# GpSimd makes the low parts of the first sixteen score tables instead of ten in both expert layers

## The chip, the core and the metric

The kernel runs on one core of one Trainium2 chip. The metric is the device time of one execution in microseconds (us), as the median of the runs shown. The core's engines are TensorE (PE in the profile; PEld is its weight load), VectorE (DVE), ScalarE (ACT), GpSimd (POOL) and SyncE (SP), which only starts transfers here.

## What is computed

Two layers of a hybrid backbone over 384 tokens (128 context, 256 latent) of width 1024. Layer 0 mixes by differential attention and gated linear attention, layer 1 by a diagonal state-space scan. Each layer ends with the same kind of expert mixer, and the change lies in it. In the reference it is

```python
def peer_ffn(h, w_query, sub_keys, u_tab, v_tab):
    q = (h @ w_query).reshape(B, L, PEER_HEADS, 2, PEER_QDIM // 2)
    s = jnp.einsum('blhtd,htnd->blhtn', q, sub_keys).astype(F32)
    s1, i1 = lax.top_k(s[..., 0, :], PEER_TOPK)
    s2, i2 = lax.top_k(s[..., 1, :], PEER_TOPK)
    cand = (s1[..., :, None] + s2[..., None, :]).reshape(B, L, PEER_HEADS, PEER_TOPK * PEER_TOPK)
    ...
    top, pos = lax.top_k(cand, PEER_TOPK)
    idx = jnp.take_along_axis(cidx, pos, axis=-1)
    g = jax.nn.softmax(top, axis=-1).astype(h.dtype)
    ...
        act = jax.nn.gelu(jnp.einsum('td,tkd->tk', hx, u_tab[ix]))
        return jnp.einsum('tk,tkd->td', gx * act, v_tab[ix])
```

There are 8 heads, 128 x 128 experts, and each token takes the 16 best experts of each head.

## The kernel before

**Dense tables in place of gathers.** For most tokens the kernel does not fetch the chosen experts. `mix_experts` goes through all 128 blocks of 128 experts: it multiplies the tokens with a block of the table `u` (a "score table", 128 x 1024), takes the gelu, multiplies with gates that are zero for experts not chosen, and multiplies with the block of `v`. A few tokens (64 in layer 0, 128 in layer 1) are left out of this, and their experts are fetched row by row by GpSimd (`Fetch`, line 2306). So a score product has 320 columns in layer 0 and 256 in layer 1.

**Two parts of each operand.** Every matmul of a score table is done three times (lines 2034 to 2036): high part by high part, high by low, low by high. The table comes by DMA into `ur` (the trace calls it `pq_ur`), ScalarE writes its rounded high part into `uh` (lines 2148 and 2150), and the low part `ul` is the difference `ur` minus `uh`. All three have two buffers, one for even and one for odd tables. Which engine makes the low part depends on the table's number n:

- The 16 query blocks (J = 16) and the tables n < LOW: GpSimd, in two halves of 512 columns (line 2292), in a counted loop. Each half waits for its own half of `uh`, and TensorE's product waits for each half (`early`, line 2039).
- The tables from LOW on: VectorE, in one instruction of 1024 columns (`table_low`, line 2348, recorded under the helper's line 163). TensorE waits for the whole table (`late`, line 2050).

**Order on VectorE around the change** (from line 2332). For each of the 16 query blocks it searches the 16 best of 128 scores (lines 2318 to 2329). It then builds the 50 candidate sums for each head, searches their 16 best and finds their places (lines 2358 to 2377). Then come the decoding steps, which turn places into expert numbers: comparisons and products over 128 x 6144 fp16 elements (lines 2392, 2405, 2421), sums that halve the tile three times (2398) and end in line 2401, and one subtraction (2426). Each of them waits until the one before has completed (`st.settle()`). Each `tensor_tensor` in them reads both inputs from SBUF. Between them `fill()` puts one `table_low`, seven calls in all, and six of them find a table to do:

```python
between = iter(range(LOW, FIRST))
def fill():
    n = next(between, None)
    if n is not None:
        table_low(n, n % 2)
```

After the last of them VectorE writes the experts' index for the fetched tokens (2435), the softmax's denominators (2438 to 2442) and the gates (2444), which raises `picked`. Then it makes table 16 and, once TensorE has transposed what was picked (line 2093) and ScalarE has copied it (2226), table 17. The gate stage follows: for each chunk of 8 tokens four comparisons and products (lines 2501 to 2505), a pair of matmuls for each token on TensorE (2059, 2060), a copy by ScalarE (2184) and one table for each two or three chunks.

**Order on TensorE.** `early` for the tables below LOW, `late` from LOW to FIRST = 16, then the wait for `picked` and nine (layer 0) or six (layer 1) transposes, then tables 16 and 17, then gate matmuls and tables in turn, then the value stage, which takes most of the time.

**Order on ScalarE.** `early(n)` (2166) takes the gelu of table n - 1 (2164) and then makes the high part of table n + 1, which waits for the table's DMA and for TensorE's product n - 1. It writes two halves while n + 1 < LOW.

**Order on SyncE.** Before it loads table n into the buffer of table n - 2, it waits for that table's low part: on GpSimd's semaphore `ulow` in the counted loop (lines 1963 to 1966), and on VectorE's `ulow2` after it (1967 to 1979).

**Order on GpSimd.** The low parts up to the last one, and only then the index's wait (2294) and the fetches.

Of the kernel before, what the change touches and what calls it, by code (L numbers as in the profile page):

```python
# [1663 lines left out]
NB = NKEYS  # L1664
CT = 8
HALF = P // 2
LOW = 10
FIRST, HOLD, TAIL = 16, 2, 4
GATED = FIRST + HOLD
ROWS_AHEAD = 2  # L1670
# [191 lines left out]
def mix_experts(nc, s, cx, d, layer, plan, hi, lo, acc, total, ahead):  # L1862
# [75 lines left out]
    with nc.Block() as block:  # L1938
        @block.sync
        def _(sp):  # L1940
            def table(block, b):
                src = d["peer_u"][layer, bass.ds(block, 1)]
                sp.dma_start(ur[:, b], src.rearrange("a p (k m) -> p (a k) m", k=KC)).then_inc(uload[b], 16)
# [5 lines left out]
            def gate(m):  # L1949
                src = gates_dram[0:plan.stored, :, m * EACH:(m + 1) * EACH, :]  # L1950
                sp.dma_start(gr[:, m % 2], src.rearrange("h p a c -> p h (a c)")).then_inc(gload[m % 2], 16)
# [10 lines left out]
            sp.dma_start(d["x_kept"], cx.x[:]).then_inc(xkept, 16)  # L1962
            with sp.Fori(0, (LOW + 2) // 2) as i:
                for b in range(2):
                    sp.wait_ge(ulow, i * 4 + 2 * (J + b) + 2)
                    table(i * 2 + b, b)
            for n in range(LOW + 2, RING + 2):
                if n == RING - 2:
# [3 lines left out]
                if n == RING:  # L1972
# [4 lines left out]
                    gate(1)  # L1977
                sp.wait_ge(ulow2, n - 2 - LOW + 1)
                table(n, n % 2)
# [5 lines left out]
            def slot(z):  # L1985
# [4 lines left out]
                if z.has(RING + 2):  # L1990
                    sp.wait_ge(ulow2, z.n + (RING - LOW + 1))
                    table(z.n + (RING + 2), b)
# [26 lines left out]
        def _(pe):  # L2019
            def product(m, b, low, base, whole=False, first=False):  # L2020

                pe.wait_ge(drained, m + 1)
                a = 0 if m < J else FROM
                o = bank[:, b, 0:T - a]
                for k in range(KC):
                    if k % (KC // 2) == 0:
                        if whole:
                            if k == 0:
                                pe.wait_ge(low, base)
                        else:  # L2030
                            pe.wait_ge(low, base + k // (KC // 2))
                    if first:
                        pe.wait_ge(nm.ready, k + 1)
                    pe.matmul(o, r32(uh[:, b, k]), r32(hi[:, k, a:T]), start=k == 0, stop=False)  # L2034
                    pe.matmul(o, r32(uh[:, b, k]), r32(lo[:, k, a:T]), start=False, stop=False)  # L2035
                    mm = pe.matmul(o, r32(ul[:, b, k]), r32(hi[:, k, a:T]), start=False, stop=k == KC - 1)  # L2036
                mm.then_inc(scored, 1)

            def early(m, b):
                product(m, b, ulow, m * 2 + 5)  # L2040

            def key_scores(j):
                pe.wait_ge(drained, j + 3)
                if j >= 2:
                    pe.wait_ge(kcopied, j - 1)
                for t in range(NT):
                    mm = pe.matmul(acc[:, j % 2, t * P:(t + 1) * P], q[:, j % 2, t * P:(t + 1) * P], keys[:, j, :], start=True, stop=True)
                mm.then_inc(keyed, 1)

            def late(n):  # L2050
                product(n + J, n % 2, ulow2, n - LOW + 1, whole=True)

# [30 lines left out]
            key_scores(J - 1)  # L2083
            for n in range(LOW):
                early(n + J, n % 2)
# [1213 lines left out]
```

## Time and profile before

| what | value |
|---|---|
| median of 3 runs | 2815.61 us |
| lowest and highest | 2810.28 and 2820.93 us |
| the profiled execution | 2813.3 us |
| its span, from the first to the last instruction | 2811.5 us |
| mean granted clock of TensorE | 0.954 of full |
| busy: PE, DVE, ACT, POOL | 2528.2, 2333.7, 1128.9, 649.1 us |

The span is one execution, seen by the profiler; 1.8 us of the profiled execution's time lie around it. Busy time counts instructions that run, matmuls with modelled ends. The decoding steps of layer 0 run from 464 to 504 us of the span, those of layer 1 from 1960 to 1999 us.

### The profile page before, as it was taken

To read this page: it belongs to the slowest core of one execution; us is meant where nothing else is said; L and a number is where in the kernel's file an instruction comes from. 1 tells how busy PE (TensorE), PEld (TensorE's weight loads), DVE (VectorE), ACT (ScalarE), POOL (GpSimd) and SP (SyncE) were. 2 spreads that over 40 slices of the span, in tenths; PEclk is the share of its full clock that TensorE was granted. 3 is DMA by queue.
4 is the path that set the end of the run, shared out by engine and by line. 5 is a ranking of instruction groups with operands and counts; after the bars stand their busy time and mean duration, and the time that the engine had idled before them with its cause. 6 is when DMAs were issued, how large, how long until landed. Compare 5 with 4: busy or idle time off the path is not lost. (4 is left out here: it accounts for less than half of the span.)

```text
span 2811.5 us, 43530 instructions
## 1 busy us (share of the span) xinstructions
PE 2528.2 (90%) x16029; PEld 2200.8 (78%) x16029; DVE 2333.7 (83%) x4678; ACT 1128.9 (40%) x1730; POOL 649.1 (23%) x486
## 2 busy tenths in 40 slices
PE   7986798788999999999898787988789999999986
PEld 3874698778899999998676776978778999999632
DVE  7877769995999999999878565558998999999876
ACT  3334344583333333333334322344474444444101
POOL 0000044001211112322110000035003555555542
PEclk9997899899999999999998898989899999999998
DMA  5730333469999999999874332324479999999995
GB/s 214 271 103 27 143 115 119 150 241 332 338 318 315 301 322 307 306 319 307 257 214 148 128 105 74 107 92 148 144 260 364 393 388 391 392 395 396 378 415 222
DMA packets 278134, 699.95 MB, mean 249 GB/s; under 512 B 105728, under 2 KB 120864, under 8 KB 271536
## 3 DMA queue, kind: packets, MB, share of 16 engines
q1 hardware_dynamic: 218112, 462.40, 47.1%
q0 software_dynamic: 55360, 201.38, 18.9%
q10 hardware_dynamic: 4464, 33.56, 3.0%
q8 instruction: 121, 1.98, 0.3%
q14 instruction: 77, 0.63, 0.1%
HBM read 636.69 MB, written 60.52 MB: 248 GB/s over the span
## 5 line engine op out<-in xcount | busy, mean ns | idle before, releaser
L2034 PE MATMUL pe_s<-hl_hi,pq_uh 128*128 128x320 f32 (+2 forms) x2304 | 713.3, 310 | 44.5 <-DVE pq_ul L163 22.9
L2035 PE MATMUL pe_s<-hl_lo,pq_uh 128*128 128x320 f32 (+2 forms) x2304 | 703.0, 305 | 0.0
L2036 PE MATMUL pe_s<-hl_hi,pq_ul 128*128 128x320 f32 (+2 forms) x2304 | 702.6, 305 | 0.0
L2130 PE MATMUL peer_acc<-val_vh,val_w 128*128 128x512 f32 x1744 | 505.1, 391 | 0.0
L2034 PEld LDWEIGHTS pe_s<-hl_hi,pq_uh 128*128 128x128 f32 x2304 | 446.5, 194 | 68.6 <-issue 40.5
L2035 PEld LDWEIGHTS pe_s<-hl_lo,pq_uh 128*128 128x128 f32 x2304 | 447.1, 194 | 8.5
L2036 PEld LDWEIGHTS pe_s<-hl_hi,pq_ul 128*128 128x128 f32 x2304 | 446.8, 194 | 0.0
L2306 POOL DMA_INDIRECT pe_frow<-in_peer_rows,pe_fidx x192 | 263.6, 1373 | 772.0 <-DVE pe_frow L2466 708.9
L2164 ACT ACTIVATE pe_A<-pe_s 128x320 f32<-128x320 f32 (+1 forms) x256 | 105.9, 414 | 735.0 <-PE pe_s L2036 734.1
L2130 PEld LDWEIGHTS peer_acc<-val_vh,val_w 128*128 128x128 f32 x1744 | 321.9, 188 | 62.9
L2306 POOL DMA_INDIRECT pe_frow<-in_peer_v,pe_fidx x192 | 260.8, 1358 | 465.0 <-DVE pe_fh L2482 255.0
L2292 POOL TENSOR_TENSOR pq_ul<-pq_ur,pq_uh 128x512 fp32r<-128x512 f32 x96 | 123.2, 1304 | 849.0 <-ACT pq_uh L2148 848.9
L163 DVE TENSOR_TENSOR pq_ul<-pq_ur,pq_uh 128x1024 fp32r<-128x1024 f32 x240 | 292.5, 1219 | 18.3 <-ACT pq_uh L2150 17.2
L2130 PE MATMUL peer_acc<-val_vl,val_w 128*128 128x512 f32 x872 | 269.3, 390 | 0.0
L2150 ACT ACTIVATE pq_uh<-pq_ur 128x1024 fp32r<-128x1024 f32 x236 | 248.1, 1051 | 32.6 <-DMA pq_ur<-in_peer_u 32.0
L163 DVE TENSOR_TENSOR val_vl<-val_vr,val_vh 128x1024 fp32r<-128x1024 f32 x174 | 212.9, 1223 | 37.9 <-ACT val_vh L2249 35.5
L2466 DVE SCALAR_TENSOR_TENSOR pe_frow<-pe_frow,pe_fh 128x1024 f32<-128x1024 f32 x192 | 228.7, 1219 | 6.5 <-DMA pe_frow<-in_peer_rows,pe_fidx 6.5
L2249 ACT ACTIVATE val_vh<-val_vr 128x1024 fp32r<-128x1024 f32 x174 | 183.5, 1054 | 79.8 <-DMA val_vr<-in_peer_v 46.4
L2130 PEld LDWEIGHTS peer_acc<-val_vl,val_w 128*128 128x128 f32 x872 | 164.0, 188 | 35.6
L2482 DVE SCALAR_TENSOR_TENSOR pe_fsum<-pe_frow,pe_fw,pe_fsum 128x1024 f32<-128x1024 f32 x94 | 120.4, 1281 | 29.5 <-DMA pe_frow<-in_peer_v,pe_fidx 29.4
L2522 DVE TENSOR_TENSOR pe_A<-pe_A,val_gr 128x320 f32<-128x320 f32 (+1 forms) x256 | 107.3, 419 | 44.9 <-DMA val_gr<-gates 44.7
L2184 ACT ACTIVATE gate_stg<-peer_acc 128x1024 f32<-128x1024 f32 x72 | 137.3, 2018 | 2.0 <-ACT gate_stg L2184 1.4
(502 smaller groups left out, 4245.9 us busy)
## 6 DMA issues: line engine op xcount, KB each, us to landing
pq_ur<-in_peer_u SPq DMA_DIRECT2D x256, 512.0 KB, 6.0
val_vr<-in_peer_v SPq DMA_DIRECT2D x192, 512.0 KB, 5.6
val_more_vr<-in_peer_v SPq DMA_DIRECT2D x64, 512.0 KB, 6.9
gates<-gate_stg ACTq DMA_DIRECT2D x29, 1024.0 KB, 6.7
val_mrow<-in_ada_rows SPq DMA_DIRECT2D x56, 512.0 KB, 6.5
val_gr<-gates SPq DMA_DIRECT2D x128, 160.0 KB, 5.5
pq_ur<-in_w_query SPq DMA_DIRECT2D x32, 512.0 KB, 3.5
s_wv<-val_out SPq DMA_DIRECT2D x24, 512.0 KB, 7.9
```

The source lines that it names most:

```text
L163: return nc.vector.tensor_tensor(r32(out), x, hi, ALU.subtract)
L2034: pe.matmul(o, r32(uh[:, b, k]), r32(hi[:, k, a:T]), start=k == 0, stop=False)
L2035: pe.matmul(o, r32(uh[:, b, k]), r32(lo[:, k, a:T]), start=False, stop=False)
L2036: mm = pe.matmul(o, r32(ul[:, b, k]), r32(hi[:, k, a:T]), start=False, stop=k == KC - 1)
L2130: mm = pe.matmul(acc[:, 2 * t + c, :], r32(lhs[:, b, w]), r32(rhs[:, b, c * 512:(c + 1) * 512]), start=False, stop=False, skip_group_check ...
L2150: nc.scalar.activation(r32(uh[:, b]), ur[:, b], copy).then_inc(uhigh2, 1)
L2184: nc.scalar.activation(out, src, copy, scale=1.0 / GATE_SCALE).then_inc(evacd, 1)
L2249: nc.scalar.activation(r32(vh[:, b]), loaded_value(n), copy).then_inc(vhigh, 1)
L2292: nc.gpsimd.tensor_tensor(r32(ul[:, b, h]), ur[:, b, h], uh[:, b, h], ALU.subtract).then_inc(ulow, 1)
L2306: nc.gpsimd.indirect_dma_start(ft.rows[:, b], None, table.rearrange("l a b m -> (l a b) m"), bass.IndirectOffsetOnAxis(ft.index[:, k:k + 1 ...
L2466: v.scalar_tensor_tensor(row, row, 1.0, ft.h[:], ALU.mult, ALU.mult, accum_out=ft.act[:, k:k + 1]).then_inc(ft.used, 1)
L2482: v.scalar_tensor_tensor(out, row, w, out, ALU.mult, ALU.add).then_inc(ft.used, 1)
```

## The change

One constant. `LOW` sets which tables GpSimd does; it is also read by the loops of SyncE, TensorE, ScalarE and VectorE described above.

```diff
--- before.py
+++ after.py
@@ -1664,7 +1664,7 @@
 NB = NKEYS
 CT = 8
 HALF = P // 2
-LOW = 10
+LOW = 16
 FIRST, HOLD, TAIL = 16, 2, 4
 GATED = FIRST + HOLD
 ROWS_AHEAD = 2
```

So in each of the two layers tables 10 to 15 are made by GpSimd in two halves each, and `between` is empty. ScalarE makes their high parts in two halves, SyncE waits for `ulow` up to table 17's load, and TensorE waits for the halves of tables 10 to 15 one by one.

## Rows read from the trace of the kernel before

**Rows 1.** The page: busy time and share of two engines, then a group of line 2292.
```profile
PE 2528.2 (90%) x16029; PEld 2200.8 (78%) x16029; DVE 2333.7 (83%) x4678; ACT 1128.9 (40%) x1730; POOL 649.1 (23%) x486
...
L2292 POOL TENSOR_TENSOR pq_ul<-pq_ur,pq_uh 128x512 fp32r<-128x512 f32 x96 | 123.2, 1304 | 849.0 <-ACT pq_uh L2148 848.9
```
**Rows 2.** Windows: window, length, busy PE, PEld, DVE, ACT, POOL, clock, DMA share, GB/s.
```profile
469.00:507.00 38.00, 24.69 (x147) 23.28 (x148) 37.28 (x30) 8.09 (x11) 0.71 (x1) 0.90 0.26 84
507.00:640.00 133.00, 109.37 (x1059) 105.14 (x1058) 121.02 (x182) 99.66 (x77) 3.67 (x4) 0.93 0.58 217
640.00:1650.00 1010.00, 954.67 (x5658) 845.17 (x5658) 863.06 (x1385) 370.94 (x600) 167.44 (x125) 0.98 0.82 274
1964.00:2002.00 38.00, 23.01 (x145) 21.70 (x146) 37.24 (x31) 7.71 (x11) 1.50 (x2) 0.81 0.25 85
2002.00:2180.00 178.00, 160.51 (x1407) 150.48 (x1407) 161.50 (x248) 116.31 (x120) 30.69 (x23) 0.96 0.77 290
```
**Rows 3.** Waits of TensorE, 464 to 509 us: total us, times, longest.
```profile
PE pe_s L2034 <- DVE pq_ul L163: 8.4, 6, 2.3
PE peer_acc L2093 <- DVE ret_pick L2444: 6.1, 1, 6.1
```
**Rows 4.** Timeline of VectorE, layer 0: start us, us, instruction.
```profile
464.36 4.35 DVE L2392 TENSOR_TENSOR dec_ge<-ret_posd,g_decode 128x6144 f16<-128x6144 f16 x1
468.75 1.23 DVE L163 TENSOR_TENSOR pq_ul<-pq_ur,pq_uh 128x1024 fp32r<-128x1024 f32 x1
469.89 3.35 DVE L2405 TENSOR_TENSOR dec_pr<-dec_ge,ret_dx 128x6144 f16<-128x6144 f16 x1
...
491.73 3.36 DVE L2392 TENSOR_TENSOR dec_ge<-ret_bd,g_decode 128x6144 f16<-128x6144 f16 x1
495.12 1.23 DVE L163 TENSOR_TENSOR pq_ul<-pq_ur,pq_uh 128x1024 fp32r<-128x1024 f32 x1
...
505.78 0.56 DVE L2444 TENSOR_TENSOR ret_pick<-ret_ex,ret_den 128x384 f32<-128x384 f32 x1
```
**Rows 5.** Timeline of VectorE, layer 1, where the decoding steps begin.
```profile
1958.64 1.20 DVE L2379 CAST ret_posd<-ret_pos 128x768 f16<-128x768 uint32 x1
1959.87 4.33 DVE L2392 TENSOR_TENSOR dec_ge<-ret_posd,g_decode 128x6144 f16<-128x6144 f16 x1
1964.24 1.23 DVE L163 TENSOR_TENSOR pq_ul<-pq_ur,pq_uh 128x1024 fp32r<-128x1024 f32 x1
```
**Rows 6.** Timeline of GpSimd, layer 1: the two halves of table 9's low part.
```profile
1958.16 1.26 POOL L2292 TENSOR_TENSOR pq_ul<-pq_ur,pq_uh 128x512 fp32r<-128x512 f32 x1 [2.12 <-ACT pq_uh L2148]
1959.38 1.61 POOL L2292 TENSOR_TENSOR pq_ul<-pq_ur,pq_uh 128x512 fp32r<-128x512 f32 x1
```
**Rows 7.** Timeline: line 2369 in layer 0, a GpSimd half beside it, line 2369 in layer 1.
```profile
449.08 1.71 DVE L2369 TENSOR_TENSOR ret_dx<-ret_ixf 128x720 f16<-128x720 f16 x1
```
```profile
449.05 1.30 POOL L2292 TENSOR_TENSOR pq_ul<-pq_ur,pq_uh 128x512 fp32r<-128x512 f32 x1
```
```profile
1945.99 0.57 DVE L2369 TENSOR_TENSOR ret_dx<-ret_ixf 128x720 f16<-128x720 f16 x1
```
**Rows 8.** Lines of VectorE, 464 to 507 us: busy us, mean ns, idle before.
```profile
L2398 DVE TENSOR_TENSOR dec_pr<-dec_pr 128x3072 f16<-128x3072 f16 (+2 forms) x9 | 11.1, 1231 | 0.2
L163 DVE TENSOR_TENSOR pq_ul<-pq_ur,pq_uh 128x1024 fp32r<-128x1024 f32 x7 | 8.6, 1224 | 0.2
```
**Rows 9.** Timeline of ScalarE, layer 0: gelus of tables 5 and 6, high part of table 10.
```profile
453.16 0.44 ACT L2164 ACTIVATE pe_A<-pe_s 128x320 f32<-128x320 f32 x1 [2.04 <-PE pe_s L2036]
...
456.68 0.44 ACT L2164 ACTIVATE pe_A<-pe_s 128x320 f32<-128x320 f32 x1 [1.60 <-PE pe_s L2036]
...
464.17 1.06 ACT L2150 ACTIVATE pq_uh<-pq_ur 128x1024 fp32r<-128x1024 f32 x1
```
**Rows 10.** DMA issues, 464 to 500 us: count, size, median us to landing.
```profile
pq_ur<-in_peer_u SPq DMA_DIRECT2D x7, 512.0 KB, 3.5
```

## The prediction

> **What bounds the kernel now.** I read the page first: TensorE and VectorE share the load, GpSimd is busy for under a quarter of the span [rows 1]. So a step given to GpSimd looks free, and the question is only what it does to the two others. The windows then say who leads around the change [rows 2]. While the places are decoded (469 to 507 us in layer 0, 1964 to 2002 us in layer 1) VectorE is busy for 37.3 and 37.2 of 38 us, TensorE for 24.7 and 23.0. In the gate stage of layer 0 (507 to 640 us) VectorE still has 121 of 133 us against 109. Only after it does TensorE lead, with 955 of 1010 us. In the decoding TensorE waits twice over: 8.4 us in six pieces for low parts, and 6.1 us in one piece for the picked gates [rows 3]. The first kind is harmless: whatever TensorE saves on tables 10 to 15 it waits longer for the gates, because they stand behind those tables in its order. All that follows hangs on the end of line 2444. It ends at 505.78 + 0.56 = 506.34 us in layer 0 [rows 4]. **The change is worth what it moves this moment, in each layer.** Nothing behind it absorbs a shift: TensorE's, VectorE's and ScalarE's next work all start from it, and their work after it stays the same.
>
> **What is taken away.** Six of the seven low parts that VectorE makes between 464 and 507 us [rows 8] go (table 16 stays). Each takes 1.23 us, but the next step starts 469.89 - 468.75 = 1.14 us after it starts [rows 4], so 1.14 us is what it holds up. 6 x 1.14 = 6.84 us a layer, 13.7 us in both: the whole gain that can be had.
>
> **What is added.** Twelve halves a layer on GpSimd, at a mean of 1.304 us [rows 1], 15.6 us in all. GpSimd has nothing else then; its fetches need the index, which VectorE writes just before the gates. Taken alone, that is hidden. But these halves would now run beside the decoding steps, and the trace shows once in each layer what that does. The same step (line 2392, same shape) takes 3.36 us at 491.73 with GpSimd idle, and 4.35 us at 464.36 and 4.33 us at 1959.87 [rows 4, 5]. In layer 1 the whole sequence can be read [rows 5, 6]. GpSimd's first half runs from 1958.16 to 1959.42. VectorE's cast starts within it and ends at 1959.84. GpSimd's second half starts at 1959.38 and takes 1.61 us instead of some 1.27: it stood until the cast was done, then ran 1.15 us to 1960.99. The step of line 2392 starts at 1959.87 and ends at 1964.20, which is 3.21 us after that half's end. So the two engines **take turns**: each waits for the instruction of the other. A second pair agrees: line 2369 takes 0.57 us alone and 1.71 us where a half of 1.30 us began just before it [rows 7].
>
> The Trainium skill (SBUF — State Buffer, Who interferes with whom) says the same of a VectorE instruction with two SBUF inputs against a GpSimd instruction that reads SBUF: the port they share is held for the full instruction, and the other blocks. By that rule, all of a half's length falls on VectorE; I price this as a rival below. It speaks against this change.
>
> **Price of a half.** From the rows it is less than the half's length, since the waiting step has already started up. At 464.36 the next start comes 468.75 - 464.36 = 4.39 us later, against 495.12 - 491.73 = 3.39 us alone [rows 4]: 1.00 us. In layer 1 1964.24 - 1959.87 = 4.37 us [rows 5]: 0.98 us. The other pair gives 1.71 - 0.57 = 1.14 us, in a case where the half had not waited first [rows 7]. I take 0.99, as the first two are the pattern that would repeat: GpSimd waits for a long step, gets the turn in the gap of 0.03 us behind it (495.12 - 491.73 - 3.36), and the next step waits. Bounds: 0 (a half that falls where VectorE reads one input) and 1.14.
>
> **How many halves pay.** In each layer 18 two-input steps lie between line 2392's first and line 2401's last: two of 2392, two of 2405, one of 2421, nine of 2398, three of 2401, one of 2426. The first already pays for table 9. Table 10's high part is ready at about 465.2 [rows 9], so its halves come into the second and third step, one each. From there I followed the schedule, with 3.39 us for each long step, 1.8, 1.0 and 0.9 us for the three sums (11.1 us for nine [rows 8]), 0.99 more where a half is taken, 3.5 us for a table to land [rows 10] after the low part two before it, and 3.5 us for a product (the gelus of tables 5 and 6 start 3.52 us apart, each as TensorE ends [rows 9]). Table 10's low part is then complete at about 474 us, table 11's at 479, 12's at 483, 13's at 490, 14's at 494 and 15's at 501. All twelve find a step to delay, and 15's product ends by about 505 us. I charge all twelve: 12 x 0.99 = 11.9 us. If half of them paid nothing, it would be 5.9 us.
>
> **Sum.** +11.9 - 6.84 = +5.0 us a layer, +10.1 us in both. The gates of layer 0 are then complete at about 511.4 us. TensorE is through with table 15 before that, so its wait for low parts does not reach the end, and the wait for the gates stays the one that counts. If that cover of some 6 us were gone, each us of a later low part would be a us of time.
>
> **Small edits, all costed at nothing.** ScalarE makes six more high parts in two halves: some 0.1 us each on an engine busy for 8.1 of 38 us [rows 2]. The load of table n + 2 waits for GpSimd's semaphore, and GpSimd's halves come up to 6 us later than VectorE's did (table 15's at 501 for 496). Tables 16 and 17 still land before the gates do. Behind the halves on GpSimd's queue stand the index copy and the fetches. They wait for line 2435, which VectorE reaches only about 2 us before the gates, after the last half. TensorE's clock: it waits longer for the gates in one piece, and is granted less than full speed (0.90 and 0.81 of it) in these stretches already [rows 2]. I put nothing on it; 1 us a layer either way would not surprise.
>
> Against its own profiled execution: 2813.3 + 10.1 = 2823.4 us. The median of the runs shown is 2.3 us above that execution, so I state 2815.6 + 10.1 = 2825.7 us. A measurement of this kernel tells about 0.5% (14.1 us) from no change, so this is "within 0.5%", on the slow side.
>
> **Rivals.**
> *The intended gain.* GpSimd's reads don't delay the fp16 steps in the long run, and the low parts come off VectorE for nothing: -13.7 us, 2801.9 us. For it: GpSimd is idle there. Against it: 4.33 and 4.35 against 3.36 us, twice out of two. It would lie just at the bound of 0.5%; half its chance is counted as faster. 0.10.
> *The whole instruction is charged.* Each half costs VectorE its 1.30 us: 15.6 - 6.84 = +8.8 us a layer, +17.6 us, 2833.2 us. This is what the skill's rule would make of it. For it: 1.14 in one row, and more where a step's start is lost too. Against it: 1.00 and 0.98. It decides from 1.16 us a half on, where both layers together pass 14.1 us. 0.17, slower.
> *GpSimd gets no turn.* VectorE's steps follow each other within 0.03 us, and GpSimd stands until the decoding is over. VectorE is then done 6.84 us sooner, at 499.5, but six products stand before TensorE's transposes: from about 500 us 6 x 3.5 = 21 us, so that the gates are picked up at 521 instead of 506.3, +15 us. In layer 1 a product has 256 columns for 320, so 2.8 us by proportion: six take 17 us, the gain of 6.84 is off again, and some 0.5 us go before the first, +11 us. Together +26 us, 2841 us. For it: a half took 1.61 us, so GpSimd does stand. Against it: it got its turn after one short cast. 0.07, slower.
> *The change doesn't act.* LOW is read by all five loops, so I see no way to it; no chance of its own.
>
> **Numbers.** Forecast 0.66, the gain 0.10, the full charge 0.17, no turn 0.07. Faster 0.05, within 0.5% 0.66 + 0.05 = 0.71, slower 0.24. Range: down to half the halves free (5.9 - 6.84 = -0.9 a layer, 2813.8 us) and 6 us for scatter between medians, as the runs shown lie 5 us to either side; up to the full charge with 2 us: 2808 to 2835 us. It leaves out the gain and the missing turn, 0.17.
>
> **What would show it.** In the profile after: line 163 makes six fewer low parts in each decoding stretch. Steps of lines 2392, 2405 and 2421 at 4.3 us instead of 3.36, sums about 1 us longer, and halves of line 2292 that last up to 4.6 us. The gates of line 2444 end at about 511 us and some 5 us later in layer 1 beside its own start. TensorE's longest wait is still for line 2444. Wrong, if the 6144-element steps stay at 3.36 us while GpSimd works, if line 2444 comes earlier than 506, or if TensorE's wait is for line 2292 up to the transposes.

## The result and the profile after

The changed kernel took 2822.78 us in the median of 9 runs, and the kernel before 2812.47 us in 9 runs beside them. The ratio is 1.0033, with a 95% interval of 1.0017 to 1.0049: a small loss of some 9 us (the two medians differ by 10.3 us), inside the 0.5% that the prediction called no change. It had said +10.1 us on 2815.6.

One thing ahead of the prediction has to be put right. `fill()` is called eight times in a layer, not seven: the eighth call stands behind line 2435. Six calls find a table, as stated, and nothing hangs on the number here; it matters for the fourth experiment below.

The first view is the page of the kernel after: the busy times, and the group of GpSimd's halves.

```profile
PE 2540.3 (90%) x16029; PEld 2210.0 (78%) x16029; DVE 2344.0 (83%) x4666; ACT 1131.0 (40%) x1742; POOL 723.4 (26%) x510
...
L2292 POOL TENSOR_TENSOR pq_ul<-pq_ur,pq_uh 128x512 fp32r<-128x512 f32 x120 | 188.7, 1596 | 852.4 <-ACT pq_uh L2148 852.1
```

VectorE has twelve instructions fewer (4666 for 4678) and is busy 10 us longer. GpSimd has 24 halves more, and all 120 now last 1.60 us in the mean, not 1.30 [rows 1]. A shift of work from one engine to the other that makes both busier is the sign to look for.

The second view is the timeline of VectorE after, in layer 0 (start us, us, instruction); `...` stands for the last sums and the short steps from line 2433 to 2442.

```profile
464.29 4.33 DVE L2392 TENSOR_TENSOR dec_ge<-ret_posd,g_decode 128x6144 f16<-128x6144 f16 x1
468.66 4.30 DVE L2405 TENSOR_TENSOR dec_pr<-dec_ge,ret_dx 128x6144 f16<-128x6144 f16 x1
473.00 6.67 DVE L2398 TENSOR_TENSOR dec_pr<-dec_pr 128x3072 f16<-128x3072 f16 x3
479.70 1.88 DVE L2401 TENSOR_TENSOR ret_pick<-dec_pr 128x384 f32<-128x384 f16 x1
481.62 4.36 DVE L2421 TENSOR_TENSOR dec_pr<-dec_ge,g_decode 128x6144 f16<-128x6144 f16 x1
486.01 6.70 DVE L2398 TENSOR_TENSOR dec_pr<-dec_pr 128x3072 f16<-128x3072 f16 x3
492.75 1.97 DVE L2401 TENSOR_TENSOR ret_row<-dec_pr 128x384 f16<-128x384 f16 x1
494.75 1.95 DVE L2426 TENSOR_TENSOR ret_bd<-ret_posd,ret_row 128x768 f16<-128x768 f16 x1
496.73 4.34 DVE L2392 TENSOR_TENSOR dec_ge<-ret_bd,g_decode 128x6144 f16<-128x6144 f16 x1
501.10 3.36 DVE L2405 TENSOR_TENSOR dec_pr<-dec_ge,ret_dx 128x6144 f16<-128x6144 f16 x1
504.49 3.63 DVE L2398 TENSOR_TENSOR dec_pr<-dec_pr 128x3072 f16<-128x3072 f16 x3
...
510.63 0.56 DVE L2444 TENSOR_TENSOR ret_pick<-ret_ex,ret_den 128x384 f32<-128x384 f32 x1
```

Every step up to 501 us is about one microsecond longer than its twin further down: 4.30 against 3.36 us for line 2405, 6.67 and 6.70 us against 3.63 for the three sums. From 501.10 on, when GpSimd is through, all are back at their old lengths. The gates are complete at 510.63 + 0.56 = 511.19 us. From line 2392's first start to this end is 46.9 us ("the stretch" from here on); before it was 506.34 - 464.36 = 42.0 us [rows 4].

The third view is the timeline of GpSimd after, layer 0. The first two rows are single halves; in the others the view merges halves that follow each other.

```profile
465.44 4.30 POOL L2292 TENSOR_TENSOR pq_ul<-pq_ur,pq_uh 128x512 fp32r<-128x512 f32 x1
```
```profile
469.71 4.38 POOL L2292 TENSOR_TENSOR pq_ul<-pq_ur,pq_uh 128x512 fp32r<-128x512 f32 x1
```
```profile
462.55 20.21 POOL L2292 TENSOR_TENSOR pq_ul<-pq_ur,pq_uh 128x512 fp32r<-128x512 f32 x8 [2.16 <-ACT pq_uh L2148]
483.35 10.51 POOL L2292 TENSOR_TENSOR pq_ul<-pq_ur,pq_uh 128x512 fp32r<-128x512 f32 x4 [0.59 <-ACT pq_uh L2148]
494.31 3.54 POOL L2292 TENSOR_TENSOR pq_ul<-pq_ur,pq_uh 128x512 fp32r<-128x512 f32 x2 [0.44 <-ACT pq_uh L2148]
```

The half that starts at 469.71 ends at 474.09. It stood until line 2405 ended (468.66 + 4.30 = 472.96) and then ran 1.13 us, while the first sum stood. That is the turn-taking of [rows 5, 6], now twelve times in a row. Table 12's low part is complete at 482.8 us (483 by the prediction's schedule), table 14's at 493.9 (494), and table 15's at 497.9 (501).

The fourth view is the waits of TensorE after, 464 to 520 us (total, times, longest).

```profile
PE peer_acc L2093 <- DVE ret_pick L2444: 11.3, 1, 11.3
PE pe_s L2034 <- POOL pq_ul L2292: 6.2, 4, 2.4
```

TensorE waits 11.3 us for the gates where it waited 6.1 [rows 3]: 5.2 us more. Its waits for low parts are shorter than before (6.2 for 8.4 us), and that brings nothing, as they lie ahead of the same wait.

In layer 1 the stretch is 47.8 us, for 41.85 before (from 1959.87 [rows 5] to the end of line 2444 at 2001.16 + 0.56 us). VectorE's timeline there shows why it is longer than in layer 0:

```profile
1961.08 0.56 DVE L2379 CAST ret_posd<-ret_pos 128x768 f16<-128x768 uint32 x1
1961.67 4.30 DVE L2392 TENSOR_TENSOR dec_ge<-ret_posd,g_decode 128x6144 f16<-128x6144 f16 x1
...
1993.78 4.40 DVE L2392 TENSOR_TENSOR dec_ge<-ret_bd,g_decode 128x6144 f16<-128x6144 f16 x1
1998.21 4.30 DVE L2405 TENSOR_TENSOR dec_pr<-dec_ge,ret_dx 128x6144 f16<-128x6144 f16 x1
```

The cast went first this time (0.56 us, for 1.20 [rows 5]), so both halves of table 9 came into the stretch, and thirteen more turns were paid in place of twelve. The cast starts 0.48 us after the half in layer 1 before (1958.64 for 1958.16) and 0.07 us ahead of it after, so which of the two comes first hangs on some tenths of a us.

### The profile page after: what moved, and what is told of

It reads as the page before. It is cut to its first block and busy times, and to the rows that moved or that the text cites. A ratio compares the mean times of both kernels' runs of the same rounds, so it can differ in the third digit from the quotient of the medians.

```text
span 2819.7 us, 43632 instructions
## 1 busy us (share of the span) xinstructions
PE 2540.3 (90%) x16029; PEld 2210.0 (78%) x16029; DVE 2344.0 (83%) x4666; ACT 1131.0 (40%) x1742; POOL 723.4 (26%) x510
## 3 DMA queue, kind: packets, MB, share of 16 engines
q8 instruction: 121, 1.98, 0.3%
## 5 line engine op out<-in xcount | busy, mean ns | idle before, releaser
L2292 POOL TENSOR_TENSOR pq_ul<-pq_ur,pq_uh 128x512 fp32r<-128x512 f32 x120 | 188.7, 1596 | 852.4 <-ACT pq_uh L2148 852.1
L2306 POOL DMA_INDIRECT pe_frow<-in_peer_v,pe_fidx x192 | 267.6, 1394 | 454.0 <-DVE pe_fh L2482 249.8
L163 DVE TENSOR_TENSOR pq_ul<-pq_ur,pq_uh 128x1024 fp32r<-128x1024 f32 x228 | 278.6, 1223 | 18.2 <-ACT pq_uh L2150 16.3
L2150 ACT ACTIVATE pq_uh<-pq_ur 128x1024 fp32r<-128x1024 f32 x224 | 235.5, 1051 | 31.5 <-DMA pq_ur<-in_peer_u 31.5
```

The costliest lines, as they stand in the source:

```text
L163: return nc.vector.tensor_tensor(r32(out), x, hi, ALU.subtract)
L2150: nc.scalar.activation(r32(uh[:, b]), ur[:, b], copy).then_inc(uhigh2, 1)
L2292: nc.gpsimd.tensor_tensor(r32(ul[:, b, h]), ur[:, b, h], uh[:, b, h], ALU.subtract).then_inc(ulow, 1)
L2306: nc.gpsimd.indirect_dma_start(ft.rows[:, b], None, table.rearrange("l a b m -> (l a b) m"), bass.IndirectOffsetOnAxis(ft.index[:, k:k + 1 ...
```

## The experiments

The stretch is used as the measure throughout, since it can be read to 0.1 us in one profile, and the total time only to several. Each stretch comes from one profiled execution.

**1. The same places, nothing read.** GpSimd writes zeros in place of the subtraction for tables 10 to 15.

```diff
-            with pool.Fori(1, (J + LOW) // 2) as i:
+            with pool.Fori(1, (J + 10) // 2) as i:
...
+            for m in range(J + 10, J + LOW):
+                for a, h in enumerate(HALVES):
+                    pool.wait_ge(uhigh, 2 * m + a + 1)
+                    nc.gpsimd.memset(ul[:, m % 2, h].bitcast(F32), 0.0).then_inc(ulow, 1)
```

> The kernel after, but for tables 10 to 15 GpSimd fills the low part with zeros (a memset, which reads nothing from SBUF), in the same halves behind the same waits; the low parts of these six tables are left out of the sum. Theory (turns at a shared read): VectorE's 6144-element steps of lines 2392, 2405 and 2421 are back at 3.36 us from the second on, and from the start of the first step of line 2392 to the end of line 2444 it takes 42.0 - 6.84 = 35.1 us in layer 0 and about the same in layer 1 (after the change: 46.9 and 47.8); ratio to before 1 - 13.7/2813 = 0.995. Rival (any GpSimd instruction in these steps holds VectorE up, read or not): steps stay near 4.3 us, the stretch some 42 to 47 us, ratio 1.000 to 1.003. Rival (the loss comes from ScalarE's halves or from TensorE's clock, not from VectorE's steps): the stretch gets shorter but the ratio stays at 1.003.

Measured: ratio 0.9958 (0.9944 to 0.9972, 5 runs, 2802.55 us against 2814.89), stretch 36.7 us in layer 0 and 35.3 us in layer 1. VectorE's timeline, layer 0 (its lines lie four further down, so 2409 is 2405 and 2396 is 2392):

```profile
467.41 4.30 DVE L2409 TENSOR_TENSOR dec_pr<-dec_ge,ret_dx 128x6144 f16<-128x6144 f16 x1
471.74 4.06 DVE L2402 TENSOR_TENSOR dec_pr<-dec_pr 128x3072 f16<-128x3072 f16 x3
475.83 1.00 DVE L2405 TENSOR_TENSOR ret_pick<-dec_pr 128x384 f32<-128x384 f16 x1
476.87 3.36 DVE L2425 TENSOR_TENSOR dec_pr<-dec_ge,g_decode 128x6144 f16<-128x6144 f16 x1
```

and GpSimd's:

```profile
468.44 0.99 POOL L2296 MEMSET pq_ul<- 128x512 f32 x2
472.83 1.05 POOL L2296 MEMSET pq_ul<- 128x512 f32 x2 [3.41 <-ACT pq_uh L2148]
```

The 4.30 us is table 9's second half, as in layer 1 above. Where GpSimd only writes, the long steps are at their old 3.36 us. The three sums take 4.06 us for 3.72 before, and the writes do not explain it. The two memsets beside them lie mostly beside the first sum, which keeps its length (1.76 us for 1.75), and end at 473.88 us; the third sum is longest, and GpSimd does nothing then. In the kernel before, one of the third sums is long too, with GpSimd idle, where others take 0.85 us (experiment 1, then before):

```profile
474.65 1.15 DVE L2402 TENSOR_TENSOR dec_pr<-dec_pr 128x768 f16<-128x768 f16 x1
```
```profile
487.63 1.05 DVE L2398 TENSOR_TENSOR dec_pr<-dec_pr 128x768 f16<-128x768 f16 x1
```

What makes these sums longer is not shown. So it is GpSimd's reads that VectorE stands for, and the intended gain exists: it is what the change would have brought without them. The Trainium skill (SBUF — State Buffer, Who interferes with whom) has a VectorE instruction with two SBUF inputs contend with GpSimd instructions that read SBUF, and not with those that only write. These rows agree: 3.36 us beside a memset, 4.30 us beside a half.

**2. The removal alone.** The kernel before; VectorE subtracts one column where it made tables 10 to 15.

```diff
-                    table_low(n, n % 2)
+                    dve.wait_ge(uhigh2, n - LOW + 1)
+                    lo_part(nc, ul[:, n % 2, 0, 0:1], ur[:, n % 2, 0, 0:1], uh[:, n % 2, 0, 0:1]).then_inc(ulow2, 1)
```

> The kernel before, with only the removal done: where VectorE made the low parts of tables 10 to 15 between its decoding steps it now subtracts one column, so the low parts of these tables are left out but for that column. Theory: each took 1.14 us off the way to the gates less some 0.1 us for the small instruction: the stretch from line 2392's first start to line 2444's end is 42.0 - 6.8 + 0.6 = 35.7 us in both layers, and the ratio to before is 1 - 12.5/2813 = 0.9955. Rival (the shift of the gates is absorbed behind them): stretch 35.7 us too, but ratio 0.998 to 1.000.

Measured: ratio 0.9957 (0.9944 to 0.9970, 5 runs), close to the 0.9955 expected, and the rival is excluded. The stretch came out as expected in one layer only. In the profiled execution layer 0's stretch ran from 463.75 to 499.14 us, 35.4 us, but layer 1's took 41.4 us. One row of VectorE's timeline holds the difference:

```profile
1965.45 0.16 DVE L163 TENSOR_TENSOR pq_ul<-pq_ur,pq_uh 128x1 fp32r<-128x1 f32 x1 [6.00 <-ACT pq_uh L2150]
```

Here too both of table 9's halves fell into the steps and were done only at 1960.6 us. Table 11's load waits for table 9's low part, whose buffer it takes, and ended at 1964.3; ScalarE's high part came behind it, and VectorE, in order, stood for the high part. This 6 us wait was not foreseen by either theory. By the stretches this execution should gain only 7.1 us, and the runs gained 12.1 (8.4 to 15.8). It was the slowest of the five (2805.85 us, the others 2800.53 to 2804.14); whether the wait was there in the others no trace shows.

**3. The addition alone.** The kernel before; behind table 9 GpSimd subtracts twelve more halves of data that nobody uses.

```diff
+    extra = s.sem("extra")
...
+            for k in range(12):
+                if k >= 6:
+                    pool.wait_ge(extra, k - 5)
+                nc.gpsimd.tensor_tensor(ft.rows[:, k % 6 // 2, k % 2 * 512:(k % 2 + 1) * 512].rearrange("p (a n) -> p a n", a=4),
+                                        hi[:, 0:4, 0:P], hi[:, 4:8, 0:P], ALU.subtract).then_inc(extra, 1)
+            pool.wait_ge(extra, 12)
```

> The kernel before, with only the addition: VectorE makes all its low parts as before, and GpSimd subtracts twelve more halves of 512 columns of data that nobody needs, back to back behind table 9's, in each layer. Theory (turns, 0.99 us each): the stretch from line 2392's first start to line 2444's end grows by 12 x 0.99 = 11.9 us to 53.9 us, the added halves last 2 to 4.6 us each where they meet a long step, and the ratio to before is 1 + 23.8/2813 = 1.0085. Rival (each half charges its whole 1.30 us): 57.6 us and 1.011. Rival (no contention in the long run, GpSimd idle time is free): 42 to 43 us and 1.000.

Measured: ratio 1.0084 (1.0067 to 1.0102, 6 runs against 11), stretch 53.6 us in both layers, that is 11.6 and 11.7 us more than before for 12 halves: 0.97 us each. The full charge (57.6 us) is excluded. GpSimd's twelve halves together, and four rows of VectorE:

```profile
467.58 33.13 POOL L2297 TENSOR_TENSOR pe_frow<-hl_hi 128x512 f32<-128x512 f32 x12
```
```profile
470.86 2.18 DVE L163 TENSOR_TENSOR pq_ul<-pq_ur,pq_uh 128x1024 fp32r<-128x1024 f32 x1
472.96 4.43 DVE L2412 TENSOR_TENSOR dec_pr<-dec_ge,ret_dx 128x6144 f16<-128x6144 f16 x1
...
505.46 3.36 DVE L2399 TENSOR_TENSOR dec_ge<-ret_bd,g_decode 128x6144 f16<-128x6144 f16 x1
508.85 1.22 DVE L163 TENSOR_TENSOR pq_ul<-pq_ur,pq_uh 128x1024 fp32r<-128x1024 f32 x1
```

The data are other tiles, written elsewhere, and VectorE's fp32 low parts of 1024 columns pay as the fp16 steps do (2.18 for 1.22 us). It is neither the tile nor the type; what counts is that both engines read at the same time. Removal and addition together give -12.1 and +23.6 us, sum +11.5 us (0.0043 less than 1, 0.0084 more, on 2814.9 us); the change itself gave +9.3 with an interval of 4.8 to 13.8.

**4. Fewer tables.** LOW = 12 and LOW = 14, otherwise the kernel after.

> LOW = 12: four halves a layer on GpSimd beside the decoding steps, two low parts fewer on VectorE. Theory (0.99 us a half, 1.14 us a low part): +3.96 - 2.28 = +1.7 us a layer on the stretch from line 2392's first start to line 2444's end, so 43.7 us in layer 0 (42.0 before, 46.9 after). Rival (there is a number of tables between ten and sixteen at which GpSimd helps, since the first halves fall into gaps): below 42.0 us.

> LOW = 14: eight halves and four low parts fewer. Theory: +7.92 - 4.56 = +3.4 us a layer, 45.3 us in layer 0, in line between LOW = 12 and LOW = 16. Rival (the loss comes with the last tables alone, which meet the steps when TensorE has no slack left): 42 to 43 us here, and the whole jump to 46.9 behind it.

Both expectations missed: the stretch of layer 0 was 47.7 us for LOW = 12 and 51.5 us for LOW = 14 (layer 1: 47.0 and 52.8), all longer than theory, and three of the four longer than with LOW = 16 in the same layer. Neither was it the rival. VectorE's timeline for LOW = 12 and then LOW = 14:

```profile
465.88 4.34 DVE L2392 TENSOR_TENSOR dec_ge<-ret_posd,g_decode 128x6144 f16<-128x6144 f16 x1
478.26 1.23 DVE L163 TENSOR_TENSOR pq_ul<-pq_ur,pq_uh 128x1024 fp32r<-128x1024 f32 x1 [8.03 <-ACT pq_uh L2150]
```
```profile
463.57 4.34 DVE L2392 TENSOR_TENSOR dec_ge<-ret_posd,g_decode 128x6144 f16<-128x6144 f16 x1
482.17 1.23 DVE L163 TENSOR_TENSOR pq_ul<-pq_ur,pq_uh 128x1024 fp32r<-128x1024 f32 x1 [14.26 <-ACT pq_uh L2150]
```

The first `fill()` stands behind the first step whatever LOW is. With LOW = 12 it asks for table 12 where the kernel before asked for table 10, and stands 8.03 us until ScalarE has its high part; with 14 it stands 14.26 us. GpSimd's halves then fall into the idle time and cost nothing: 42.0 - 2.3 + 8.0 = 47.7 us, the stretch measured. In layer 1 the waits are 7.45 and 15.65 us, and the same sum gives 47.0 and 52.9 us, for 47.0 and 52.8 measured. At LOW = 16 nobody asks, so this wait does not exist there.

**5. Fewer tables, asked for where they stood.** As 4, with the first two (four) of the eight places left empty.

The edit of `fill()`'s list for LOW = 12; for 14 it says 4.

```diff
-            between = iter(range(LOW, FIRST))
+            between = iter([None] * 2 + list(range(LOW, FIRST)))
```

> LOW = 12, with VectorE's first two filling places left empty, so that tables 12 to 15 are made at the places where the kernel before makes them. If the miss at LOW = 12 was VectorE's wait for ScalarE's high part at the first place, that wait (8.0 us) is gone, four halves take their turns, and the stretch from line 2392's first start to line 2444's end is 42.0 + 4 x 0.99 - 2 x 1.14 = 43.7 us in layer 0. Rival (the halves cost more than 0.99 us where low parts of VectorE stand among the steps): 45 us or more.

> LOW = 14, with VectorE's first four filling places left empty, so that tables 14 and 15 are made where the kernel before makes them. Same theory: eight halves and four low parts fewer, 42.0 + 7.9 - 4.6 = 45.3 us in layer 0, and no wait of VectorE for ScalarE above 2 us. Rival (GpSimd's tables come late through their turns, so that VectorE waits for table 14's high part at its place all the same): 47 us or more, with a wait of line 163 for line 2150.

Measured, one run each: 44.5 and 43.5 us for LOW = 12 (layers 0 and 1), 45.1 and 45.2 us for LOW = 14, and the wait of line 163 for line 2150 is gone from the steps. The 44.5 is a fifth turn: the cast ran alone again. VectorE's first rows for LOW = 12 show where the halves end:

```profile
463.35 4.31 DVE L2392 TENSOR_TENSOR dec_ge<-ret_posd,g_decode 128x6144 f16<-128x6144 f16 x1
467.69 4.30 DVE L2405 TENSOR_TENSOR dec_pr<-dec_ge,ret_dx 128x6144 f16<-128x6144 f16 x1
472.02 6.74 DVE L2398 TENSOR_TENSOR dec_pr<-dec_pr 128x3072 f16<-128x3072 f16 x3
478.79 1.95 DVE L2401 TENSOR_TENSOR ret_pick<-dec_pr 128x384 f32<-128x384 f16 x1
480.77 1.22 DVE L163 TENSOR_TENSOR pq_ul<-pq_ur,pq_uh 128x1024 fp32r<-128x1024 f32 x1
481.92 3.35 DVE L2421 TENSOR_TENSOR dec_pr<-dec_ge,g_decode 128x6144 f16<-128x6144 f16 x1
```

| tables of GpSimd | theory, layer 0 | layer 0 | layer 1 |
|---|---|---|---|
| 10 (before) | 42.0 | 42.0 | 41.9 |
| 12, places kept | 43.7 | 44.5 | 43.5 |
| 14, places kept | 45.3 | 45.1 | 45.2 |
| 16 (after) | 47.0 | 46.9 | 47.8 |

So it goes up from the first pair of tables on, by an estimate of 2 x 0.99 - 1.14 = 0.84 us a table. The loops take tables in pairs, so 12 and 14 are the only numbers in between, and GpSimd helps at neither.

**6. One instruction a table.** The kernel after, with one subtraction of 1024 columns in place of two halves for tables 10 to 15.

```diff
-            with pool.Fori(1, (J + LOW) // 2) as i:
+            with pool.Fori(1, (J + 10) // 2) as i:
...
+            for m in range(J + 10, J + LOW):
+                pool.wait_ge(uhigh, 2 * m + 2)
+                nc.gpsimd.tensor_tensor(r32(ul[:, m % 2]), ur[:, m % 2], uh[:, m % 2], ALU.subtract).then_inc(ulow, 2)
```

> The kernel after, but GpSimd makes the low parts of tables 10 to 15 in one instruction of 1024 columns each, not two of 512. Theory (a turn lasts as long as GpSimd's instruction, some 2.4 us, and the next step saves only 0.17 us of it): 6 x 2.25 = 13.5 us in place of 11.9, the stretch of layer 0 is 42.0 - 6.8 + 13.5 = 48.7 us, and a 6144-element step that meets one lasts about 5.6 us. Rival (the price is one per turn whatever its length): 6 x 0.99, 41.1 us, and steps of 4.35 us.

Measured: 48.5 us in layer 0 (47.6 in layer 1). Two steps that met one, and GpSimd's instruction between them (here line 2395 is 2392 and line 2408 is 2405):

```profile
494.91 5.41 DVE L2395 TENSOR_TENSOR dec_ge<-ret_bd,g_decode 128x6144 f16<-128x6144 f16 x1
497.61 4.94 POOL L2295 TENSOR_TENSOR pq_ul<-pq_ur,pq_uh 128x1024 fp32r<-128x1024 f32 x1 [0.51 <-ACT pq_uh L2148]
500.35 5.42 DVE L2408 TENSOR_TENSOR dec_pr<-dec_ge,ret_dx 128x6144 f16<-128x6144 f16 x1
```

5.41 - 3.36 = 2.05 us for one instruction of double length against 0.98 us for a half. The price goes with the length of GpSimd's instruction, not with the number of turns. The expected 2.25 us was 0.2 us too much, and that layer 0's 48.5 us lies so near the expected 48.7 is luck: there the cast ran alone, so one half of table 9 more was paid (0.98 us).

**7. One read.** The kernel after, with a copy of the table in place of the subtraction for tables 10 to 15.

```diff
-            with pool.Fori(1, (J + LOW) // 2) as i:
+            with pool.Fori(1, (J + 10) // 2) as i:
...
+            for m in range(J + 10, J + LOW):
+                for a, h in enumerate(HALVES):
+                    pool.wait_ge(uhigh, 2 * m + a + 1)
+                    nc.gpsimd.tensor_copy(r32(ul[:, m % 2, h]), ur[:, m % 2, h]).then_inc(ulow, 1)
```

> The kernel after, but GpSimd copies the table in place of subtracting its high part, for tables 10 to 15, in the same halves: one read from SBUF and not two; the low parts of these tables are not computed. Theory (any read of GpSimd takes the shared read while VectorE's step needs it for its second input): the steps that meet a copy are longer than 3.36 us by about the copy's length less 0.2 us. Rival (only GpSimd's instructions with two inputs collide): steps at 3.36 us and a stretch near 35 to 36 us, as with the memset.

Measured: stretch 40.0 and 38.8 us; in layer 1 long steps of 3.65 us, 0.29 more than alone. One of them, with the copy ahead of it and the step ahead of that (line 2396 is 2392, line 2409 is 2405):

```profile
1950.32 4.33 DVE L2396 TENSOR_TENSOR dec_ge<-ret_posd,g_decode 128x6144 f16<-128x6144 f16 x1
1951.38 3.73 POOL L2296 CAST pq_ul<-pq_ur 128x512 fp32r<-128x512 f32 x1
1954.68 3.65 DVE L2409 TENSOR_TENSOR dec_pr<-dec_ge,ret_dx 128x6144 f16<-128x6144 f16 x1
```

So one read is enough to collide, and the rival (only GpSimd's two-input instructions collide) falls: the stretch would have been at 35 to 36 us. A copy costs 0.3 us where a subtraction costs 1.0 because it is shorter. Call a turn the time that GpSimd's instruction runs on after VectorE's step has ended. For the copy it is 1951.38 + 3.73 - (1950.32 + 4.33) = 0.46 us. The three lengths then agree with the expectation's "less 0.2 us":

| GpSimd's instruction | turn, us | the next long step is longer by, us | difference |
|---|---|---|---|
| copy, 512 columns (here) | 0.46 | 0.29 | 0.17 |
| subtraction, 512 columns (after, 465.44) | 1.12 | 0.94 | 0.18 |
| subtraction, 1024 columns (experiment 6) | 2.23 | 2.06 | 0.17 |

**The times of the experiments with one run.** Experiments 1 to 3 have five or six runs each. The others have one, beside one of the kernel before:

| run | time, us | before beside it, us | difference | both stretches against before |
|---|---|---|---|---|
| LOW = 12 | 2822.64 | 2816.72 | +5.9 | +10.8 |
| LOW = 14 | 2834.26 | 2816.72 | +17.5 | +20.5 |
| 12, places kept | 2817.40 | 2811.01 | +6.4 | +4.1 |
| 14, places kept | 2813.61 | 2811.01 | +2.6 | +6.5 |
| one instruction a table | 2821.03 | 2816.72 | +4.3 | +12.2 |
| copy | 2800.50 | 2816.72 | -16.2 | -5.1 |

Single times of the kernel before lie between 2809.6 and 2825.4 us, so these differences test nothing finer than some us. The copy's is the farthest off. In its profile the first stretch starts 3.9 us earlier than before (460.47 for 464.36), and the part between the two stretches is 3.7 us shorter. The trace does not say why; that part takes from 1448.7 to 1455.8 us in the eleven profiles, in no order of LOW.

## Why the prediction was right, point by point

- **What bounds.** The end of line 2444 sets the time, and TensorE's slack ahead of it is worth nothing. Shown three times, within the intervals of the times: the stretches changed by -11.9 us (both layers) in experiment 1, +23.3 in 3 and +10.9 after the change, and the times by -11.8, +23.6 and +9.3 us. Experiment 2 agrees less well: -7.1 us in the stretches of the profiled execution, -12.1 us in the times.
- **What is taken away.** 6.84 us a layer was right: with one column left, experiment 2 gave 6.6 us in layer 0. Layer 1 can't show it, because of its 6 us wait.
- **What is added.** 0.99 us a half, from two rows of the kernel before; twelve of them measured 0.97 each in experiment 3. In the change itself: 46.90 - 41.98 + 6.84 = 11.8 us for twelve in layer 0, and 12.8 us in layer 1.
- **How many pay.** Twelve in layer 0, as followed. In layer 1 it was thirteen, since the order of the cast and table 9's first half turned round. This term was 1 us too small; part of it comes back ahead of the stretch, where the cast no longer stood (0.56 us for 1.20).
- **Small edits.** Put at nothing, and experiment 1 bears it out for the halves on ScalarE and the waits of SyncE: it has them all, and its time fell as its stretches did. TensorE's granted clock in the stretches was 0.85 and 0.78 after, for 0.91 and 0.83 before; what that cost or gave back no run separates.
- **TensorE's cover.** The last product ended at 511.2 - 11.3 = 499.9 us, not by 505: table 15's halves came 3 us sooner than in the schedule. The cover was larger than stated.
- **The rivals.** That GpSimd gets no turn fell with the first trace: the two engines alternate. The intended gain is real only when GpSimd does not read (experiment 1). The full charge fell by experiment 3, 53.6 us and not 57.6.
- **Against the total.** +10.1 us forecast, +9.3 measured, interval 4.8 to 13.8. The two profiled spans differ by 8.2 us where the stretches differ by 10.9. The part between the stretches is 3.0 us shorter after (1450.5 for 1453.5 us), which is within what it varies by in these profiles; why it varies stays open. That 9.3 comes so near to 10.1 is in part chance: the stretches alone say 10.9, and the interval of the times is 9 us wide. In absolute terms the forecast was 2825.7 and 2822.78 was measured: the difference is the base, as the median of the kernel before moved from 2815.61 (3 runs) to 2812.47 (9 runs).
- **What the prediction did not see.** That a low part asked for too early makes VectorE wait for ScalarE. It played no part at LOW = 16, but it was the greater part of the result at 12 and 14.

A version that beats both was not found. What the numbers point to is the other way: table 9 on VectorE would cost one low part (1.14 us) and save the turns that cast and first step pay for its halves (some 0.6 and 1.0 us). That is below 1 us a layer, which no comparison of times here could tell, and it was not tried.

## What to carry to other kernels

Before giving a step to an idle engine, look in the trace for the same instruction beside that engine and without it; two rows with one shape and two durations were enough to price a half within some 0.02 us (0.99 against 0.97 in experiment 3). Then count what the receiving engine takes from the giving one: here a low part saves VectorE 1.14 us and costs it 1.98. And when a boundary between two engines is moved, check where in its order each engine now asks for its first item; a wait of 7 to 16 us came from that alone.

## What the runs showed of the hardware that was not expected

- The charge for a turn is less than the length of the instruction that holds it: 0.97 to 1.00 us for a subtraction of 512 columns that runs about 1.27 us alone, 2.05 us for one of 1024. In three lengths the next step lost the turn less 0.17 or 0.18 us. The Trainium skill (SBUF — State Buffer, Terms) has the port held for the full instruction while the other engine blocks. By that, as an estimate, the twelve would cost 12 x 1.27 = 15.2 us, and in experiment 3 they cost 11.6 and 11.7.
- The two engines alternated strictly over the whole stretch, one instruction each, though VectorE's steps follow each other within 0.03 to 0.04 us: after the change, in layer 0, twelve steps in a row each stood for one half, and neither engine was shut out.
- GpSimd's memset of 512 columns (0.52 us), which reads nothing, held up no long step (3.36 us beside it), and the longer sums of experiment 1 are not shown to come from it.
- A cast of VectorE with one SBUF input takes turns too: 0.56 us where it starts ahead of the half, 1.1 to 1.7 us where it starts behind it.
